# Four reorderings in a two-layer diffusion trunk: gated tiles, in-projection halves, scan maps, gate products

### Which function is being tuned?

```python
def conv_ffn(x, p):                       # at the end of each layer
    u = dwconv3(x @ p['ffn_up'], p['ffn_conv_w'], p['ffn_conv_b'])
    gate, val = jnp.split(u, 2, axis=-1)  # 2 x 2816 columns
    return (jax.nn.silu(gate) * val) @ p['ffn_down']

def odd_mixer(hn, p, ctx):                # layer 1
    proj = hn @ p['w_in']                 # the in-projection
    zc, zd = jnp.split(proj, [C_COLS], axis=-1)
    ...
    g = jax.nn.sigmoid(gd) @ p['g2']      # the gates
    ...                                   # RWKV-7 recurrence, both directions (wkv)
    y = head_layernorm(y_f + y_b, ...)
    y = y + jnp.sum(r * k * p['r_k'], axis=-1, keepdims=True) * v
    oc = y.reshape(b, L, HC * NC) * g
    ...                                   # Mamba-2 scan, both directions (ssd)
    return jnp.concatenate([oc, od], axis=-1) @ p['w_out'], (S_f, S_b, H_f, H_b)

def ssd_scan(x, dt, A, Bm, Cm, S0):       # chunks of 128 tokens
    decay_in = jnp.where(causal, jnp.exp(jnp.where(causal, seg, 0.0)), 0.0)
    scores = jnp.einsum('bcihn,bcjhn->bcijh', Ch, Bh) * decay_in
    y_intra = jnp.einsum('bcijh,bcjhp->bcihp', scores, xdt)
    ...
    y_inter = jnp.einsum('bcihn,bchpn->bcihp', Ch * jnp.exp(acum)[..., None], S_start)
```

### Which lines change?

Gated tiles: tiles 2 and 3 are split once tile 20 is gated, and tiles 4 to 13 right behind the last up-projection column's products, ahead of that column's exit from PSUM; tiles 14 to 21 follow as before. In-projection: each block is split and waited for in two halves, TensorE passes the barrier ahead of it without waiting, and small constants are made later. Scan: the exponentials of the maps come ahead of the one for the carried decay, the products that need only the maps come first, the state is updated before the output's gating, and the prefix scan for the RWKV part moves from step 5 to step 9. Gates: the products for `g` move from `post` into the last job's links, and the output weights are requested after the last `yi`.

```diff
+        def pass_phase(eng, who):
+            phase_no[who] += 1
+            eng.drain().then_inc(phase, 1)
...
         def ffn_act(act, l, shift):
...
+                    if n == 2 * FT - 1:
+                        gate_silu(m)
                     act.wait_ge(sg("up_prod"), 2 * FT * l + n + 1)
+                    if n == 2 * FT - 1:
+                        for t in range(4, LAST_BEHIND + 1):
+                            g_hi(t)
...
+                if m == FT - 2:
+                    g_hi(2)
+                    g_hi(3)
-            for t in range(2, FT):
-                act.activation(gh(t), G(t), ACT.Copy).then_inc(sg("g_hi"), 1)
+            for t in range(LAST_BEHIND + 1, FT):
+                g_hi(t)
...
         def ffn_dve(dve, l, gain, shift, ch):
...
+                    if n == 2 * FT - 1:
+                        for t in range(4, LAST_BEHIND + 1):
+                            g_lo_dve(t)
                     dve.wait_ge(sg("centre_tap"), 2 * FT * l + n + 1)
...
+                if m == FT - 2:
+                    g_lo_dve(2)
+                    g_lo_dve(3)
-            for t in range(2, FT):
+            for t in range(LAST_BEHIND + 1, FT):
                 g_lo_dve(t)
...
             if shift is not None:
-                in_lo(dve, 0)
+                in_lo_half(dve, 0, 0)
             res_add(dve, s, 8)
             residual_dve(dve, s, 9, gate, early_psum)
+            if shift is not None:
+                in_lo_half(dve, 0, 1)
...
         def mix1_pe(pe):
...
-                pe.wait_ge(sg("in_lo"), 12 + q + 1)
+                pe.wait_ge(sg("in_lo"), in_halves(q, 0))
...
+                def second_half(k):
+                    if k == KT // 2:
+                        pe.wait_ge(sg("in_lo"), in_halves(q, 1))
...
                 if q == 0:
+                    pe.wait_ge(sg("res_done"), RES0[2] - 1)
                     column(0, toks=EARLY, before=first)
-                    part_turn(pe, 1, 1)
+                    pe.wait_ge(sg("res_done"), RES0[2])
                     n = 1
-                    column(1, toks=EARLY)
+                    column(1, toks=EARLY, before=lambda k: part_turn(pe, 1, 1) if k == 1 else None)
...
         def mix1_dve(dve, ch):
...
+                    if n == 1:
+                        constants()
...
         def ssd_pe(pe):
             def back(u):
-                pe.wait_ge(sg("ssd_ct"), u + 1)
                 pe.wait_ge(sg("ssd_m"), u + 1)
...
+                for hd in (0, 1, 4, 5, 2, 3, 6, 7):
+                    pe.matmul(out(hd), xtok[...], M_b[...], ...)
+                pe.wait_ge(sg("ssd_ct"), u + 1)
+                for hd in (0, 4, 1, 5, 2, 6, 3, 7):
+                    ins = pe.matmul(out(hd), sst[...], ct_b[...], ...)
...
         def ssd_act(act):
-                act.wait_ge(sg("ssd_acum"), u + 1)
-                if u >= 3:
-                    act.wait_ge(sg("ssd_state"), u - 2)
-                    act.wait_ge(sg("ssd_ct"), u - 2)
-                act.activation(er(u), bank(4), ACT.Exp).then_inc(sg("ssd_er"), 1)
                 act.wait_ge(sg("ssd_seg"), u + 1)
...
                 act.activation(de_b[:, 8 * x:8 * x + 8], M3[:, :, end], ACT.Copy).then_inc(sg("ssd_de"), 1)
+                act.wait_ge(sg("ssd_acum"), u + 1)
...
+                act.activation(er(u), bank(4), ACT.Exp).then_inc(sg("ssd_er"), 1)
...
         def ssd_dve(dve, ch):
...
-                if u == 5:
+                if u == 9:
                     dve.wait_ge(sg("reset_loaded"), 16)
                     dve.wait_ge(sg("wkv_sw"), 2)
                     dve.tensor_tensor_scan(cum_b[:, :], c_reset2[:, :], swx_b[:, :], 0.0, ALU.mult, ALU.add)\
...
         def wkv_last(n):
-                [("start", n, 0), ("z", n, 0), ("z", n, 1)] + \
-                [("yi", n, 0), ("yi", n, 1)] + [("chain", n, i) for i in range(9)] + [("ye", n, 0), ("ye", n, 1)]
+                [("start", n, 0), ("z", n, 0), ("z", n, 1), ("chain", n, 0), ("yi", n, 0), ("chain", n, 1), ("chain", n, 2),
+                 ("yi", n, 1), ("chain", n, 3)] + \
+                [piece for i in range(4, 9) for piece in (("gate", n, i - 4), ("chain", n, i))] + \
+                [("gate", n, 5), ("gate", n, 6), ("gate", n, 7), ("ye", n, 0), ("ye", n, 1)]
...
+                elif kind == "gate":
+                    g, (a, b) = i // 2, HALF[i % 2]
+                    ...
+                    ins = mm(pe, spair(g % 2, a, b), g2s[:, P * g:P * g + P], low(2, a, b))
...
         def post_pe(pe):
-            def gates(j):
-                ...
-                for a, b in SEG:
-                    ins = mm(pe, pair_ap(2, a, b), g2s[:, P * j:P * j + P], low(2, a, b))
...
             for j in range(4):
-                gates(j)
                 sums(j)
                 unit(j % 2, ((4, 5), (4, 5), (0,), (1,))[j])
...
-            leave_phase(pe, PE_)
+            pass_phase(pe, PE_)
             mix1_pe(pe)
             ssd_prep_pe(pe)
             ssd_pe(pe)
             leave_phase(pe, PE_)
             wkv_pe(pe)
-            leave_phase(pe, PE_)
+            pass_phase(pe, PE_)
             begun = post_pe(pe)
...
         def _(sp):
                 if n == first_after_wkv:
-                    sp.wait_ge(phase, 4 * WKV_LEFT)
+                    sp.wait_ge(sg("ssd_tok"), 5)
+                    ...
+                    sp.wait_ge(sg("wkv_yi"), 2 * JOBS)
```

More of the change, by code:

```diff
@@ L689, in build @@
         gh_conv, gh_stat = rounded("g_hi_conv", "work", W0 + FT * NT, 4 * NT), rounded("g_hi_stat", "stat", 0, 2 * NT)
+        gh_wide = wh_b[:, SLOT + FT * P:2 * SLOT]
+        assert SLOT - FT * P >= 2 * NT and (FT // 2) % 2 == 1
+        LAST_BEHIND = 13
         gl = lambda t, a=0, b=NT: tile(gl_b, t, a, b)
         def gh(t, a=0, b=NT):
-            for buf, n in ((gh_stat, 2), (xl_b, KT), (xh_b, KT), (gh_conv, 4)):
+            for buf, n in ((gh_stat, 2), (gh_wide, 2), (xl_b, KT), (xh_b, KT), (gh_conv, 2)):
                 if t < n:
@@ L800, in ffn_act, with gate_silu, g_hi @@
         def ffn_act(act, l, shift):
+            def gate_silu(m):
+                act.wait_ge(sg("conv_done"), 2 * FT * l + 2 * m + 1)
+                a = tile(cacc, 2 * (m % 2))
+                act.activation(a, a, ACT.Silu).then_inc(sg("gate_silu"), 1)
+            def g_hi(t):
+                act.wait_ge(sg("gated"), FT * l + t + 1)
+                act.activation(gh(t), G(t), ACT.Copy).then_inc(sg("g_hi"), 1)
             for m in range(FT):
@@ L811, in ffn_act @@
                         w_hi_act(act, l, m // 2 + 1, part, WP)
-                act.wait_ge(sg("conv_done"), 2 * FT * l + 2 * m + 1)
-                a = tile(cacc, 2 * (m % 2))
-                act.activation(a, a, ACT.Silu).then_inc(sg("gate_silu"), 1)
+                if m < FT - 1:
+                    gate_silu(m)
                 if m in (4, 5):
-                    act.activation(gh(m - 4), G(m - 4), ACT.Copy).then_inc(sg("g_hi"), 1)
-            act.wait_ge(sg("gated"), FT * (l + 1))
-            for t in range(2, FT):
-                act.activation(gh(t), G(t), ACT.Copy).then_inc(sg("g_hi"), 1)
+                    g_hi(m - 4)
+                if m == FT - 2:
[3 more added lines that the diff above has]
+                g_hi(t)
             s = 2 * l + 1
@@ L1562, in in_rounded @@
             return wi_b[:, IN_W * (q % 2):IN_W * (q % 2) + in_w(q)]
+        in_halves = lambda q, part: 12 + 2 * q + part + 1
         def in_hi(act, q):
-            i, w = in_block[q], in_w(q)
+            i, w = in_block[q], in_w(q) // 2
             act.wait_ge(full[i % RING], 16 * parts_before[i % RING][i + 1])
@@ L1569, in in_hi, with in_lo_half @@
                 act.wait_ge(*released[i - 2])
-            act.activation(in_rounded(q), ring[:, SLOT * (i % RING):SLOT * (i % RING) + w], ACT.Copy).then_inc(sg("in_hi"), 1)
-        def in_lo(dve, q):
[L1573 to L1577, removed]
+            at = SLOT * (i % RING)
+            for part in range(2):
+                act.activation(in_rounded(q)[:, w * part:w * part + w], ring[:, at + w * part:at + w * part + w], ACT.Copy)\
+                    .then_inc(sg("in_hi"), 1)
+        def in_lo_half(dve, q, part):
+            i, w = in_block[q], in_w(q) // 2
+            dve.wait_ge(sg("in_hi"), in_halves(q, part))
+            at = SLOT * (i % RING) + w * part
+            dve.tensor_tensor(wl_b[:, at:at + w], ring[:, at:at + w], in_rounded(q)[:, w * part:w * part + w].bitcast(F32),
+                              ALU.subtract).then_inc(sg("in_lo"), 1)
+        def in_lo(dve, q):
+            for part in range(2):
+                in_lo_half(dve, q, part)
         dt_raw, dt_sel = stat[0:8, 0:NT], stat[0:8, NT:NT + 104]
@@ L1599, in column, with beside_last @@
                                          before, p1, toks, in_cut(n))
+                def second_half(k):
+                    if k == KT // 2:
+                        pe.wait_ge(sg("in_lo"), in_halves(q, 1))
+                def beside_last(k):
```

(107 more changed lines are left out.)

12 lines of the change are left out of this document (1 added, 11 removed).

### What did one profiled run look like?

How to read it: one execution, slowest core, us unless ns; L and a number is a source line. 1 busy time by engine, 2 the same in 40 slices (tenths; PEclk the granted TensorE clock), 3 DMA queues, 4 the chain that set the end, 5 groups by cost and what they waited for, 6 DMA issues and landing times.

```text
span 2072.2 us, 41354 instructions
## 1 busy us (share of the span) xinstructions
PE 1976.6 (95%) x18397; PEld 1751.7 (85%) x18397; DVE 1112.8 (54%) x2033; ACT 687.0 (33%) x1226; POOL 141.4 (7%) x135
## 2 busy tenths in 40 slices
PE   5999999999999999989999799999899999999997
PEld 3785444999999999989996588888758999999997
DVE  3236744575555552254645777777646555556223
ACT  3223545343333242132336523323113332334111
POOL 2000000000000000000005512222000000000000
PEclk8999999999999999999999899999899999999999
DMA  9024738122122223232210000000201222122322
GB/s 351 30 82 171 261 120 303 52 82 81 58 66 82 69 56 84 57 98 62 82 51 24 7 3 4 3 3 4 88 19 64 82 82 70 55 81 57 85 60 75
DMA packets 141521, 163.92 MB, mean 79 GB/s; under 512 B 2368, under 2 KB 106864, under 8 KB 141344
## 3 DMA queue, kind: packets, MB, share of 16 engines
q1 hardware_dynamic: 137872, 148.81, 22.3%
q0 software_dynamic: 3472, 12.48, 1.7%
HBM read 157.52 MB, written 3.75 MB: 78 GB/s over the span
## 4 chain that ended last, share of the span: by engine, by line
PE 87%; DVE 7%; DMA 3%; issue 2%; ACT 2%; POOL 0%; DVEq 0%; SPq 0%; ACTq 0%
PE ps L221 84%; DMA ring<-in_ada_w 2%; DVE work L2475 1%; PE ps L1222 1%; DVE work L493 1%; DMA ring<-in_l_w_out 0%; DVE small L1357 0%; ACT work L1974 0%; PE ps L457 0%; PE ps L2230 0%; PE ps L342 0%; DVE work L2013 0%; DVE x_lo_r L499 0%; PE ps L2248 0%; DVE work L2533 0%
## 5 line engine op out<-in xcount | busy, mean ns | idle before, releaser
L221 PE MATMUL ps<-x_hi_r,w_lo 128*128 128x320 f32 (+3 forms) x2240 | 522.9, 309 | 4.3 <-ACTq L205 3.3
L221 PE MATMUL ps<-x_lo_r,w_hi 128*128 128x320 f32 (+2 forms) x1792 | 426.3, 309 | 8.2 <-DVE g_lo L842 8.2
L221 PE MATMUL ps<-x_hi_r,w_hi 128*128 128x320 f32 (+2 forms) x1792 | 429.0, 311 | 0.9 <-issue 0.9
L221 PEld LDWEIGHTS ps<-x_hi_r,w_lo 128*128 128x128 f32 (+1 forms) x2240 | 374.8, 187 | 6.4 <-ACTq L205 3.5
L221 PE MATMUL ps<-work 64*64 64x64 f32 (+7 forms) x4762 | 325.2, 262 | 16.5 <-ACT work L1286 5.8
L221 PEld LDWEIGHTS ps<-x_lo_r,w_hi 128*128 128x128 f32 x1792 | 307.1, 189 | 8.8 <-DVE g_lo L842 8.7
L221 PEld LDWEIGHTS ps<-work 64*64 64x64 f32 (+3 forms) x4762 | 216.6, 146 | 105.6 <-issue 65.8
L221 PEld LDWEIGHTS ps<-x_hi_r,w_hi 128*128 128x128 f32 x1792 | 303.8, 188 | 1.3 <-issue 1.3
L673 DVE SCALAR_TENSOR_TENSOR work<-ps,par,work 128x511 f32<-128x511 f32 (+1 forms) x188 | 103.4, 550 | 263.9 <-ACT work L807 256.4
L721 DVE TENSOR_TENSOR w_lo<-ring,w_hi 128x1024 fp32r<-128x1024 f32 (+1 forms) x152 | 158.4, 1077 | 92.3 <-ACT w_hi L710 92.2
L807 ACT ACTIVATE work<-ps,par 128x640 f32<-128x640 f32 x88 | 77.8, 884 | 388.9 <-PE ps L221 388.9
(11 more groups left out here) (372 smaller groups left out, 2427.7 us busy)
## 6 DMA issues: line engine op xcount, KB each, us to landing
ring<-in_ada_w SPq DMA_DIRECT2D x24, 2048.0 KB, 8.0
ring<-in_ffn_up SPq DMA_DIRECT2D x44, 1024.0 KB, 7.1
ring<-in_ffn_down SPq DMA_DIRECT2D x16, 1408.0 KB, 7.0
ring<-in_l_w_in SPq DMA_DIRECT2D x11, 1024.0 KB, 5.2
ring<-in_l_w_out SPq DMA_DIRECT2D x4, 2048.0 KB, 8.9
ring<-in_l_w_in SPq DMA_DIRECT2D x3, 2048.0 KB, 11.2
h<-in_xT POOLq DMA_DIRECT2D x1, 2560.0 KB, 14.8
out_yT<-work POOLq DMA_DIRECT2D x2, 768.0 KB, 4.0
```

Source lines behind the costliest of these rows:

```text
L221: return pe.matmul(out, lhsT, rhs, start=first, stop=last)
```

### How long did it take before?

| | |
|---|---|
| median of 3 runs | 2069.59 us (2068.89 to 2074.15) |
| profiled execution, its own time | 2074.0 us |
| its span | 2072.2 us, mean granted TensorE clock 0.979 |
| TensorE products busy | 1976.6 us, 95% |
| VectorE busy | 1112.8 us, 54% |
| ScalarE busy | 687.0 us, 33% |
| GpSimd busy | 141.4 us, 7% |
| chain that ended last | TensorE 87%, VectorE 7%, DMA 3%, issue 2%, ScalarE 2% |

### Did it help?

| | before | after |
|---|---|---|
| median | 2071.34 us (four runs) | 2040.90 us (2039.63 to 2042.36, four runs) |
| span of the profiled execution, granted clock | 2072.2 us, 0.979 | 2039.9 us, 0.984 |
| TensorE busy / idle in the span | 1976.6 / 95.6 us | 1965.0 / 74.9 us |

What follows compares the result with a forecast made beforehand. TensorE sets the end, its products filling 95% of the span; each part is worth the idle time and low clock removed, less new queueing. Terms 9 + 6 + 5 + 5 = 25 us gave 2045 us, range 2032 to 2058.

Steps and rivals of the forecast that it cites:

- Gated tiles, forecast 9 us: Down-projection starts: 4.1 us wait and 2.3 us low clock mostly go, less 2 us new waiting; 9 us in all.
- In-projection, forecast 6 us: From 882 to 925: 6.9 us idle and 3.4 us clock; second-half tiles still made on VectorE, so 6 us gained.
- State-space scan, forecast 5 us: Scan stage, 10.7 of 59 us idle: exponential off the chain gives about 5 us; the prefix scan only moves.
- The first step: State-space scan: each of ten steps has an exponential ahead of its maps on the chain; removing it gives about 5 us.
- The second step: State-space scan: the 2.25 us prefix scan only moves to the tail, where nothing hides it.
- Gates, forecast 5 us: From 1480 to 1530, 6.1 us idle: earlier weight request and gate products moved out give 5 us net; links pay part.
- The way to the other side: Junctions: splits delay next weights, gate products stretch recurrence links, gains return as later waits; 2070 us; same 0.08, slower 0.04.

### Why the forecast held, and where its terms were off

The kernel was forecast to become 25 us faster, 2045 us in a range from 2032 to 2058; it became 30.4 us faster, 2040.9 us. The main cause is the one forecast: in five stretches TensorE waits less, and since it waits less, it no longer runs at a low clock in and behind the waits. Cut at the same products, the stretches that the change touches lost 35.0 us in the profiles: 11.0 at the gated tiles of two layers, 8.0 at the in-projection, 7.6 in the state-space scan, 8.4 at the gates. 2.9 us were lost again ahead of the first changed instruction, where profiles of this work differ by up to 6.4 us; the spans of the two profiles differ by 32.3 us. Every term was set too low, 25 us in all against 35.0; that the whole time came nearer to the forecast than the terms did is partly luck, as it rests on that scatter.

**Gated tiles, forecast 9 us, got 11.0.** The step was that a wait of 4.1 us per layer and 2.3 us of low clock go, less about 2 us of new waiting on VectorE. The new wait is there and where it was expected, at the next weight block, but 1.1 us long. With this part alone undone the two stretches grew by 10.8 us and the kernel took 2050.0 us; behind the returned wait 25.5 us of gapless products ran at a granted clock of 0.88 against 1.00. This term was only mis-sized.

**In-projection, forecast 6 us, got 8.0.** The step was that 10 us of idle time and low clock lie at its head, and that tiles still to be made on VectorE keep 4 of them. They did hold TensorE, but for 1.3 us only. Of 6.9 us of idle time 1.6 are left, and the clock there went from 0.92 to 1.00, which saved 9.5 us; this term was mis-sized. The last 478 products then took 1.5 us more, at a low clock without any gap, in a stretch that takes about 70.2 or 71.7 us in kernels that are alike there. With the barrier alone put back the head grew by 3.2 us: 1.6 us of idle time, the rest clock. What the split in halves and the later constants gave was not tried apart.

**State-space scan, forecast 5 us, got 7.6.** The first step was that an exponential of the carried decay delays the maps in each of ten steps, 5 us together. Its direction was right: with that exponential ahead of the maps again the stage took 4.2 us more, of which up to 1.4 can be a stretch of low clock that also came where the scan was left as changed. The count of ten is not borne out, as the chain before passes through this exponential in four steps. The second step failed. It said that the prefix scan "only moves to the tail, where nothing hides it". Put back to the middle, with its copy and its two exponentials, it made the stage 2.8 us longer. In the tail VectorE would otherwise stand idle for 1.1 us for the last step's products, and the scan and the copy behind it fill that, so they cost 1.6 us there; in the middle the chain is VectorE's, and the same stretch of its work grew by 4.4 us. The term also priced idle time alone: that fell from 10.7 to 7.9 us, and the products' busy time from 48.2 to 43.4. The new order of products on TensorE and the earlier update of the state were not tried alone.

The copy took 0.49 us in the tail and 1.55 us in the middle, where a GpSimd multiplication was running; the scan took 1.50 us in the middle, ahead of one, and 2.33 us in the tail, just behind one. This agrees with the Trainium skill, "SBUF — State Buffer", section "SBUF: two separate sides": VectorE and GpSimd share one pair of ports under an exclusive lock, which VectorE needs in a two-port mode or with two inputs from SBUF (then only against a GpSimd instruction that reads SBUF), and the one that comes second waits for the other's whole instruction.

**Gates, forecast 5 us, got 8.4.** The idle time of 6.1 us was read rightly, and that the recurrence's last links would pay part of the gain: they pay 0.9 us. The term was mis-sized, as it took the gate products for a cost of the links only and put no price on the low clock. Before the change TensorE stood idle for 3.9 of the links' 9.2 us, and the gate products fill that. Over the stage idle time fell by 4.8 us, and the products' busy time by 3.6, as the clock rose from 0.92 to 1.00. Neither half of the part does this by itself. With the weights requested late the stage took 86.2 us; with the gate products back in the last stage, together with the barrier and the order of the bonus products, 85.0; before 87.2, with both changes 78.7. Alone they save 1.0 and 2.2 us, together 8.4. Before, the mean products (6.3 us) and the first gate products (1.25 us) filled most of the 10 us transfer. With the gate products moved out and the request still late, TensorE waited 5.2 us for the weights, and the products behind ran at a granted clock of 0.92. With the request early and the gate products not moved, the links were idle for 3.9 us again and ran at 0.73.

The way to the other side, that each gain would return as a later wait, did not come about: the recurrence and all stages that the change leaves alone kept their length within 0.3 us, apart from the start. The forecast priced the clock in two terms, the gated tiles and the in-projection, and not in the other two; behind the waits of layer 0's gated tiles, at the head of the in-projection, in the scan and at the gates the granted clock rose from between 0.90 and 0.97 to 1.00. What the Trainium skill says in "TensorE: Matmul & The Clock Gate", section "What's actually happening", that "the default state is throttled, and activity releases the throttle", agrees with these rows. The low clock in the in-projection's last products is another case, as no wait stood ahead of it.

### What carries over to other kernels?

Price a stop of the busiest engine as its idle time plus the low clock in the products behind it; here a wait of 4.1 us cost some 6.5 us in each layer, the 5.4 us that its removal gave and the 1.1 us of new waiting. When two delays lie side by side, neither is worth much alone; look for what else would still stop the engine before pricing a removal. Work that can go anywhere belongs where its engine waits for another one: here a scan and a copy cost 1.6 us at the end of a stage and 4.4 us in its middle. Look there at the neighbour on the shared ports too, as beside it the copy took 1.55 us instead of 0.49, and the scan 2.33 instead of 1.50.

### What was not expected of the hardware?

TensorE's clock fell without any long stop. In the recurrence's last links before the change no wait was longer than 0.6 us, yet the granted clock of those 9.2 us was 0.64 on the mean, with 1.2 and 2.4 GHz (0.5 and 1) as the two levels; with eight products put between and behind these links it was 1.00, and the links with this additional work took 10.1 us.

It also fell without any wait. Behind twenty products of two columns, 2.13 us with no gap ahead of them or behind, the same 96 large products took 14.1 us in three profiles and 15.7 us in the other five, where their first 4 us ran at a mean clock of 0.57 to 0.62.

The stretch up to the first up-projection column took between 450.8 us and 457.2 us in eight profiles of kernels that do the same there. In the longest of them the first 50 us had a granted clock of 0.74, in the shortest 0.86; the same twenty small products took 4.36 us in the profile of the changed kernel and 2.32 us in that of the kernel before.
